# Second-half input split moved earlier into other buffers, and weight loads of the last four chunks paced at two under way

## The edit

1. **Buffers.** In the second half the roles are exchanged: x is split into `hh`, `hl` and the hidden tiles into `xh`, `xl` (`xs_hi`, `xs_lo`, `mids_hi`, `mids_lo` are chosen by half). What lay over these four buffers later is exchanged with them.
2. **The split of x.** Instead of eight high parts on ACT and eight low ones on DVE behind v7, one high part is made in each of k4, k5 and v0 to v5, and one low part in each of k5, k6 and v1 to v6.
3. **Stage G on ACT.** For chunks 0 and 4 ACT makes the decay factors in the last unit of `kv`, ahead of the SiLU of that unit's result, and no longer behind it.
4. **Pacing.** From the first q tile to the last load of `mid` (64 loads: 8 q, 40 `w_mix`, 8 `yb`, 8 `ya`), SP issues a load only after the load two before it in the order has landed.

```diff
+X_HIGH = [("k", 4), ("k", 5)] + [("v", j) for j in range(6)]
+X_LOW = [("k", 5), ("k", 6)] + [("v", j) for j in (1, 2, 3, 4, 5, 6)]
...
+        xs_hi, xs_lo, mids_hi, mids_lo = (xh, hh), (xl, hl), (hh, xh), (hl, xl)
+        XH_AT, XL_AT, HH_AT, HL_AT = HH_AT, HL_AT, XH_AT, XL_AT
...
-            for n in load_order():
+            order = load_order()
+            paced = range(order.index(first_plain), order.index(first_tail + 16))
+            for at, n in enumerate(order):
                 b, before = raw_of[n], raw_after[n]
+                if at in paced:
+                    landed = order[at - 2]
+                    sp.wait_ge(w_loaded[raw_of[landed]], 16 * raw_fills[landed])
                 if before is not None:
                     sp.wait_ge(*released(before))
...
-                    if p == 0 and at == ("v", HEADS - 1):
-                        act.wait_ge(acc_done, u.u + 1)
-                        for k in range(DT):
-                            act.wait_ge(x_in[1][k // (DT // 2)], 16)
-                            A(xh[:, k, :], h[:, k, :], ACT.Copy, scale=vecs[:, V_N1 + k:V_N1 + k + 1]).then_inc(nm["hi"], 1)
+                    if p == 0 and at in X_HIGH:
+                        k = X_HIGH.index(at)
+                        act.wait_ge(acc_done, ffn[0][-1].u + 1)
+                        act.wait_ge(x_in[1][k // (DT // 2)], 16)
+                        A(hh[:, k, :], h[:, k, :], ACT.Copy, scale=vecs[:, V_N1 + k:V_N1 + k + 1]).then_inc(nm["hi"], 1)
+                    if u is kv[p][-1]:
+                        stage(NCH * p, "G")
...
                 for s in STAGES:
-                    stage(c, s)
+                    if c % NCH or s != "G":
+                        stage(c, s)
...
-                    if at == ("v", HEADS - 1) and p == 0:
-                        for k in range(DT):
-                            low(2, k, V_N1)
+                    if p == 0 and at in X_LOW:
+                        low(2, X_LOW.index(at), V_N1)
...
-                    features(u, xh, xl, ready=(nm["ready"], DT * (2 * p + 1)) if at == ("k", 0) else None)
+                    features(u, xs_hi[p], xs_lo[p], ready=(nm["ready"], DT * (2 * p + 1)) if at == ("k", 0) else None)
```

More of the change, by code:

```diff
@@ L645, in ffn_piece @@
                     act.wait_ge(ff["prod"], ffi(u) + 1)
-                    A(hh[:, u.i - sum(FF_GROUPS[:u.g]), :], up_s[:, :], ACT.Copy).then_inc(ff["hi"], 1)
+                    A(mids_hi[u.p][:, u.i - sum(FF_GROUPS[:u.g]), :], up_s[:, :], ACT.Copy).then_inc(ff["hi"], 1)
                 elif u.g == len(FF_GROUPS) - 1:
@@ L649, in ffn_piece @@
                     act.wait_ge(ff["down"], dni(u) + 1)
-                    A(xh[:, u.i, :], h[:, u.i, :], ACT.Copy, scale=vecs[:, V_NM + u.i:V_NM + u.i + 1]).then_inc(nm["hi"], 1)
+                    A(xs_hi[u.p][:, u.i, :], h[:, u.i, :], ACT.Copy, scale=vecs[:, V_NM + u.i:V_NM + u.i + 1]).then_inc(nm["hi"], 1)
                     square(i, u.i)
@@ L920, in low @@
                 dve.wait_ge(nm["hi"], DT * i + k + 1)
-                STT(xl[:, k, :], h[:, k, :], vecs[:, vcol + k:vcol + k + 1], xh[:, k, :].bitcast(f32), mult, sub)\
+                STT(xs_lo[i // 2][:, k, :], h[:, k, :], vecs[:, vcol + k:vcol + k + 1],
+                    xs_hi[i // 2][:, k, :].bitcast(f32), mult, sub)\
                     .then_inc(nm["ready"], 1)
@@ L950, in hidden_low @@
                     t = u.i - sum(FF_GROUPS[:u.g])
-                    TT(hl[:, t, :], up_s[:, :], hh[:, t, :].bitcast(f32), sub).then_inc(ff["ready"], 1)
+                    TT(mids_lo[u.p][:, t, :], up_s[:, :], mids_hi[u.p][:, t, :].bitcast(f32), sub).then_inc(ff["ready"], 1)
             def ffn_piece(u):
@@ L1441, in ffn_piece @@
                         between = {2: lambda: spread(0, aux[0])}
-                    features(u, xh, xl, ready=(nm["ready"], DT * 2 * u.p) if u.kind == "gate" and u.i == 0 else None,
+                    features(u, xs_hi[u.p], xs_lo[u.p], ready=(nm["ready"], DT * 2 * u.p) if u.kind == "gate" and u.i == 0 else None,
                              between=between)
@@ L1445, in ffn_piece @@
                     t0 = u.p * FT + sum(FF_GROUPS[:u.g])
-                    features(u, hh, hl, ready=(ff["ready"], t0) if u.i == 0 else None)
+                    features(u, mids_hi[u.p], mids_lo[u.p], ready=(ff["ready"], t0) if u.i == 0 else None)
             def l2_sum(e, j):
@@ L1629, in mid_piece @@
                 if u.kind == "v":
-                    features(u, xh, xl)
+                    features(u, hh, hl)
                 elif u.kind in PROJ:
```

## The program it belongs to

```python
h = x + 0.5 * swiglu(rmsnorm(x, n1), w_gate1, w_up1, w_down1)        # D_FF = 2816
n = rmsnorm(h, nm);  proj = n @ w_in    # q|k|v | out-gate | beta, decay | gMLP u, v | gates A, B
q, k, v = silu(causal_conv(qkv, 4 taps));  q, k = l2norm(q), l2norm(k)
o   = gated_delta_rule_chunked(q, k, v, beta, decay)                 # 8 heads of 128, a state runs along the positions
y_a = (rmsnorm(o) * silu(g_out)) @ dn_w_o
y_b = spatial_gating(gelu(u), gelu(v)) @ gm_w_o                      # mixes groups of 128 positions
h = h + (sigmoid(gate_a) * y_a + sigmoid(gate_b) * y_b) @ w_out
h = h + 0.5 * swiglu(rmsnorm(h, n2), w_gate2, w_up2, w_down2)
out = rmsnorm(h, final)
```

## The kernel as it stood

| | before |
|---|---|
| time, median of three runs | 1438.87 us (1412.19, 1438.87, 1502.11) |
| the profiled execution | 1414.05 us, span of its slowest core 1412.2 us |
| spans of the eight cores | 1401.6 to 1412.2 us |
| busy in the span: PE, its weight loads, DVE, ACT, POOL | 1357.5 (96%), 1068.6 (76%), 756.6 (54%), 552.6 (39%), 139.6 us (10%) |
| read from HBM | 165.58 MB, 118 GB/s over the span |
| loads `w_mix`, `ya`, `yb`, q: issue to landing | 4.4, 5.9, 4.5, 4.8 us (medians) |

### One profiled run, no edit

The page is one execution under the profiler, slowest core; times in us unless marked ns, Lnnn a source line. Parts: engine busy times, 40 slices in busy tenths (PEclk is TensorE's granted clock), DMA queues, the critical chain, the costliest instruction groups (busy, mean ns, idle before and its releaser), DMA issues.

```text
span 1412.2 us, 25195 instructions; the slowest of 8 cores (1401.6 to 1412.2 us)
## 1 busy us (share of the span) xinstructions
PE 1357.5 (96%) x10746; PEld 1068.6 (76%) x10746; DVE 756.6 (54%) x1249; ACT 552.6 (39%) x823; POOL 139.6 (10%) x174
## 2 busy tenths in 40 slices
PE   6999999999999899999999999999978998999997
PEld 5788888888877688887888788787767665654786
DVE  4544344344668765354464435556775453423897
ACT  4422232223456642322342233345642351322785
POOL 1000000000275100000000000123311011010000
PEclk9999999999999999999999999999998999999999
DMA  5333333332433222222213222222216665447895
GB/s 169 112 104 90 102 93 102 92 99 73 140 101 100 63 76 88 78 71 80 89 62 90 76 75 68 69 84 75 89 61 190 188 192 180 137 150 251 262 338 191
DMA packets 47343, 167.74 MB, mean 119 GB/s; under 512 B 5280, under 2 KB 5424, under 8 KB 47232
## 3 DMA queue, kind: packets, MB, share of 16 engines
q1 hardware_dynamic: 45792, 161.31, 36.7%
q0 software_dynamic: 1296, 4.56, 1.0%
q10 hardware_dynamic: 144, 0.26, 0.0%
HBM read 165.58 MB, written 0.52 MB: 118 GB/s over the span
## 4 chain that ended last, share of the span: by engine, by line
PE 91%; DVE 5%; ACT 2%; issue 2%; DMA 1%; SPq 0%; DVEq 0%; ACTq 0%
PE acc L1353 21%; PE acc L1354 20%; PE acc L1355 20%; PE acc L1402 8%; PE acc L1373 2%; PE acc L1375 2%; PE acc L1374 2%; PE aux L1567 2%; PE aux L1557 1%; PE acc L1387 1%; PE aux L1609 1%; DVE w_lo L914 1%; PE aux L1450 1%; PE aux L1524 1%; PE aux L1537 1%
## 5 line engine op out<-in xcount | busy, mean ns | idle before, releaser
L620 ACT ACTIVATE w_hi<-w_raw 128x1024 fp32r<-128x1024 f32 (+1 forms) x236 | 245.1, 1041 | 566.4 <-PE acc L1355 550.1
L1353 PE MATMUL acc<-xh,w_hi 128*128 128x512 f32 (+1 forms) x960 | 386.9, 403 | 7.5 <-DVE xl L921 5.7
L1354 PE MATMUL acc<-xl,w_hi 128*128 128x512 f32 (+1 forms) x960 | 376.4, 392 | 0.0
L1355 PE MATMUL acc<-xh,w_lo 128*128 128x512 f32 (+1 forms) x960 | 376.2, 392 | 0.0
L914 DVE TENSOR_TENSOR w_lo<-w_raw,w_hi 128x1024 fp32r<-128x1024 f32 (+1 forms) x202 | 240.6, 1201 | 54.1 <-ACT w_hi L620 53.0
L1353 PEld LDWEIGHTS acc<-xh,w_hi 128*128 128x128 f32 (+1 forms) x960 | 180.9, 188 | 50.1 <-issue 8.8
L1354 PEld LDWEIGHTS acc<-xl,w_hi 128*128 128x128 f32 (+1 forms) x960 | 181.0, 188 | 39.6 <-issue 3.0
L1355 PEld LDWEIGHTS acc<-xh,w_lo 128*128 128x128 f32 (+1 forms) x960 | 180.8, 188 | 39.7
L1353 PE MATMUL acc<-hh,w_hi 128*128 128x512 f32 x352 | 139.6, 396 | 0.0
L1354 PE MATMUL acc<-hl,w_hi 128*128 128x512 f32 x352 | 137.1, 389 | 0.0
L1355 PE MATMUL acc<-hh,w_lo 128*128 128x512 f32 x352 | 137.1, 389 | 0.0
(11 more groups left out here) (287 smaller groups left out, 1587.4 us busy)
## 6 DMA issues: line engine op xcount, KB each, us to landing
w_raw<-in_w_gate SPq DMA_DIRECT2D x44, 512.0 KB, 3.5
w_raw<-in_w_up SPq DMA_DIRECT2D x44, 512.0 KB, 3.5
w_raw<-in_w_gu SPq DMA_DIRECT2D x44, 512.0 KB, 5.9
w_raw<-in_w_mix SPq DMA_DIRECT2D x40, 512.0 KB, 4.4
w_raw<-in_w_down SPq DMA_DIRECT2D x32, 512.0 KB, 3.6
w_raw<-in_w_dn SPq DMA_DIRECT2D x22, 512.0 KB, 10.1
w_raw<-in_w_k SPq DMA_DIRECT2D x16, 512.0 KB, 3.5
w_raw<-in_w_v SPq DMA_DIRECT2D x16, 512.0 KB, 3.4
```

The costliest lines, as they stand in the source:

```text
L620: A(his[b][:, 0:w], raws[r][:, 0:w], ACT.Copy).then_inc(w_hi_done, 1)
L1353: MM(o, hi[:, k, :], a[:, k, part], start=(k == 0), stop=False)
L1354: MM(o, hi[:, k, :], z_[:, k, part], start=False, stop=False)
L1355: last = MM(o, lo[:, k, :], a[:, k, part], start=False, stop=(k == kt - 1))
```

## Measured

Run time went down by 0.83%.

The changed kernel took **1401.13 us** (median of five runs; its undisturbed ones 1400.91, 1400.92 and 1401.13) against 1412.19, 1412.75 and 1415.4 for the kernel before. The ratio is 0.9917, with a 95% interval of 0.9900 to 0.9933: by this ratio 11.7 us, or 0.8%, faster. Forecast were 1404.8 us and a range of 1393 to 1418. The profiled execution took 1400.91 us (span of its slowest core, core 0: 1399.1), 13.1 us less than the one the prediction was worked out from.

The account below looks back on a forecast made before the run. PE's own work plus its waits bounds the kernel. Early split 7.4 us (8.2 − 0.5 − 0.3) plus pacing 1.8 us gives 9.2 us off 1414.05: 1404.8 us, range 1393 to 1418.

Parts of the forecast that it names:

- Hand-over, 8.2 us: Between v7 and the second half: removing 5.75 us of PE idle and 2.45 us of clock loss gains 8.2 us.
- Low parts in k5 and k6, 0.5 us: Near v0 and v2: two low parts on DVE make v0's convolution 1.2 us late, PE waits 0.5 us.
- Stage G: Chunk 0: PE waits 0.3 us for scaled k; moving ACT's part ahead of SiLU is worth 3.4 us; chunk 4 nothing.
- Sum of the first part, 7.4 us: Early split with early stage G and exchanged buffers: 8.2 − 0.5 − 0.3 = 7.4 us, bounds 0.6 and 8.2.
- Pacing, 1.8 us: PE's "issue" waits at runs of 64 small matmuls: code late behind weight loads; pacing gains 1.8 us.
- The evidence from the quiet chunks: Chunks 0 to 3: same runs, weight queue at 25.5%, no gap; at 55.2% gaps come, so loads delay code.
- A code packet waits for its turn: "Issue" gaps: code doesn't wait for the loads ahead, so pacing gives nothing; 1406.7 us, chance 0.22.
- Pacing ends nearly all gaps: "Issue" gaps: pacing gains 9.0 us and one clock fall of 2.45 us; 1395.2 us, chance 0.12.
- DVE can't take the low parts in: k units: both early parts cost 2.3 us, PE waits 3.9 instead of 0.5 us; 1408.2 us, chance 0.15.
- the wait only gets another name: Hand-over: PE waits for the first gate's weight split or the decay factors instead; about 1411 us, chance 0.04.
- Pacing starves PE: 1070 to 1250 us: landings past 6.0 us make PE wait for raw weights; about 1446 us, chance 0.04.

Follow-up runs that it names:

- e7: Changed kernel with the low parts of k5 and k6 moved into v units (v1, v2, v2, v3, v4, v5, v5, v6); mean span 1393.9 ± 0.3 us.
- e3: Changed kernel with stage G of chunks 0 and 4 on ACT put back behind the last v unit's SiLU; mean span 1402.3 ± 0.4 us.
- e1: Changed kernel without the pacing wait ahead of the 64 loads; mean span 1397.3 ± 0.3 us.
- e2: Kernel before with nothing but the pacing wait ahead of the 64 loads; mean span 1403.1 ± 0.3 us.
- e5: Changed kernel without pacing, each feed-forward load in chunks 0 to 3 followed by an unread copy to spare DRAM; mean span 1397.4 ± 0.4 us.
- e6: Changed kernel without pacing, paced loads that refill a buffer (but not `ya`) cut to an eighth of their columns; mean span 1390.8 ± 0.3 us.

## Afterwards

### Why the prediction was right, and where it was not

- **Hand-over, 8.2 us:** held. Idle 5.75 us gone, the clock 1.00, the first gate at once.
- **Low parts in k5 and k6, 0.5 us:** the place and the cause held, with 0.66 us measured; e7 takes it away by taking them away. What the step left out is the clock: on three of eight cores the short wait cost 1.6 us more. I had counted a clock fall only behind the long wait of the earlier trace rows.
- **Stage G:** 0.21 us of waiting for 0.3; its move ahead of the SiLU worth 3.56 us of PE's waiting for 3.4 (e3), and for chunk 4 nothing, as the unchanged 102.2 us show. It came 7.3 us earlier on core 7 (by each core's wait near 40 us) for 8 expected.
- **Sum of the first part, 7.4 us:** 7.1 in the stretch where it acts. e1 shows 8.5 ± 0.4 in all. Some of the rest is chunk 4, 26.3 us for 27.5, which is clock again: behind the wait of 2.24 us near 1040 the granted clock of the changed kernel was 0.61 from 1038 to 1042 on core 0 and 1.00 on core 7, as these two rows show (core 0 first). It is for the most part the same cores: in the seven profiled executions with the early split and the 0.66 us wait, 15 of the 17 undisturbed cores whose clock fell at 447 fell near 1040 too, and 2 of the 35 others; in the kernel before 7 of 8 did. Why one fall goes with the other stays open.

```profile
1038.00:1042.00 4.00, 2.85 (x68) 2.46 (x69) 3.83 (x11) 0.00 (x0) 0.00 (x0) 0.61 0.02 4
```

```profile
1038.00:1042.00 4.00, 4.00 (x63) 3.32 (x50) 3.82 (x7) 0.00 (x0) 0.00 (x0) 1.00 0.02 4
```

- **Pacing, 1.8 us: the mechanism held, the size was a thin guess.** It gave 2.7 ± 0.4 us alone (e2) and 2.0 ± 0.5 on top of the early split, and 3.3 us in chunks 5 to 7 of the profiled pair. That 1.8 lies near the lower of these is luck: I had sized it by the one gap with a third load in front, on the slowest core, and the gaps are a draw, 3.7 to 9.5 us on the eight cores before, 1.7 to 6.3 after. The eight cores together, 6.5 us before and 4.0 after, show what one gap on one core could not. In the profiled pair the slowest core before had the worst draw (9.0 us at the two lines), so this pair shows 13.1 us for 11.7. Over all cores and runs the whole is 10.6 ± 0.5 us for the 9.2 forecast: 8.5 for 7.4 and 2.0 for 1.8, taken in the order of e1.
- **The evidence from the quiet chunks was wrong**, though its conclusion stood: e5 filled their queue and got no gap. The code's pace was the missing condition: 10.2 matmuls per us there and 14.5 in chunks 5 to 7.
- **A code packet waits for its turn** (first rival): out: e2 has a gain, and two loads under way differ from three. (e6 doesn't speak against it, as thin loads also have smaller packets to wait for.) The Trainium skill, page "DMA: Bandwidth & Descriptors", section "Queues, rings and completion order", has each engine go round its queues by packets. By that alone loads behind the first would not matter; here 1.1, 3.7, 5.5 and 6.2 us of gaps with one, two, three and any number under way say that they do, and the measurement decides.
- **Pacing ends nearly all gaps** (second rival): out, 4.0 us are left. What ended them was less traffic (e6).
- **DVE can't take the low parts in**, and **the wait only gets another name**: neither; 0.66 us is near the 0.5 and far from the 3.9.
- **Pacing starves PE:** no wait for raw weights with two under way, 25 us with one.

What a gap with code in front of it looks like after the change, on core 0 with two loads under way (the largest left): a run of 64 broken after 27, and a packet of the code queue that begins between 1218.8 and 1219.2, some 2.4 us before PE goes on, as in the earlier trace rows. This is the rule: in the kernel before all 50 "issue" waits of the eight cores between 1070 and 1300 us end 2.2 to 3.5 us after a code packet began, half of them 2.35 to 2.46 us after. There are some 24 such packets per core in these 230 us, so by chance about one wait in seven would (an estimate from these counts).

```profile
1218.90 0.41 PE L1580 MATMUL aux<-dn_TTc,dn_Xc 32*32 32x32 f32 x27 [0.22 <-DVE dn_Xc L1148]
1221.42 0.58 PE L1580 MATMUL aux<-dn_TTc,dn_Xc 32*32 32x32 f32 x37 [2.12 <-issue]
```

```profile
q8 instruction: 1, 0.02, 15.1%
```

### What to carry to other kernels

An idle time of PE that the profile puts down to "issue" at a run of tiny matmuls is late code if a packet of the code queue began 2.2 to 3.5 us before PE goes on: look then at the bytes of loads under way ahead of it and at how few long matmuls lie between such runs, and limit the loads to what still feeds PE (two of 512 KB here). A limit has a price that can be read beforehand: landing time over the number under way against the interval at which loads are wanted. And size a gain by all cores, not by the slowest one of one execution, when its waits differ from core to core.

### What the runs showed of the hardware that I had not expected

- A wait of 0.66 us can cost more in clock than in waiting: 1.6 us, on three of eight cores that run the same program with the same wait.
- Late code needs both a queue full of loads and fast code: 48.4% of queue share with sparse code gave 0 us, 46.1% with dense code 9.2 us per core behind late code packets, 18.2% with dense code 0.4 us. The Trainium skill, page "Runtime: NRT & Kernel Launch", section "Instruction fetch mechanics", has the fetch of the next block mostly hidden: so it is in chunks 0 to 3, and so it is not where 64 matmuls go by in 0.75 us beside full loads.
- At 512 KB under way, two halves of a load left PE waiting 3.4 us for weights, one whole load 24.8 us; the gaps were 2.4 and 1.1 us. So two transfers of half the size feed PE better than one whole. Whether they also hold its code up more is not shown, as code could arrive while PE stood for weights.
